# A trunk with a mixture of experts: the two experts of a pair interleaved, further blocks ahead or behind

### What does this kernel compute?

```
def expert_block(xb, e):                 # one block of rows of one expert
    h = silu(xb @ w1[e]) * (xb @ w3[e])  # w1, w3: 1024 x 512
    return h @ w2[e]                     # w2: 512 x 1024
# rows sorted by expert, cut in blocks; out[token] += gate * row, over the token's two experts
x = layer_norm(ALPHA * x + gate2 * out)
```

### What was edited?

The two experts of a pair are worked together, one block each: w1 and w3 of the first, w1 of the second, the turn of the first's hidden rows, w3 of the second, w2 of the first, the turn of the second's, `combine` of the blocks before, the turn of both experts' `pick` rows, w2 of the second. Selection, splitting and gates run once for both blocks. Further blocks of the pair's first expert are worked ahead of this, those of its second expert behind it. The matrices of a pair come in the order w1, w3, w1, w3, w2, w2, in places that follow this order, and the places of the next layer's first units are released accordingly. The core of the diff:

```diff
-FIRST_PLACES = ((FIRST_KEPT, 0, 1), (2, 3, 4), (5, SEVENTH_KEPT, 0), (1, 2, 3))
-PLACES = ((4, 5, 0), (1, 2, 3))
+FIRST_PLACES = ((FIRST_KEPT, 0, 3), (1, 2, 4), (5, SEVENTH_KEPT, 2), (0, 1, 3))
+PLACES = ((4, 5, 2), (0, 1, 3))
+FIRST_STREAM = ((0, 1), (1, 0), (1, 1), (0, 2), (1, 2), (2, 0))
...
+        xe_second = sb("xe_second", [P, KD, BLOCK])
...
+        xes = (xe, xe_second[:])
...
-                        if u == 0:
+                        if u == 2:
                             sp.wait_ge(y_ready, sp.snap(before_last))
                         else:
-                            sp.wait_ge((h1_ready, h3_ready, y_ready)[u - 1], sp.snap(done))
+                            sp.wait_ge({0: h1_ready, 1: h3_ready, 3: y_ready}[u], sp.snap(done))
...
-                def expert_done(e):
-                    n = sp.value_load(blocks_i[0:1, bass.ds(e, 1)], min_val=1, max_val=T // BLOCK)
+                def pair_done(pair):
+                    n = sp.value_load(blocks_i[0:1, bass.ds(2 * pair, 1)], min_val=1, max_val=T // BLOCK)
                     sp.reg_add(done, done, n)
-                def once_read(role):
-                    sp.wait_ge((h1_ready, h3_ready, y_ready)[role], sp.snap(done))
+                    sp.reg_mov(first_done, done)
+                    n = sp.value_load(blocks_i[0:1, bass.ds(2 * pair + 1, 1)], min_val=1, max_val=T // BLOCK)
+                    sp.reg_add(done, done, n)
+                def once_read(q, role):
+                    sp.wait_ge((h1_ready, h3_ready, y_ready)[role], sp.snap(done if q else first_done))
...
-                for n, s in zip(range(1, RING + 1), range(RING)):
+                for s, (e, i) in enumerate(FIRST_STREAM):
                     mixer_left(s, None)
-                    matrix(n // 3, n % 3, s)
+                    matrix(e, i, s)
                 filled(sp, l, ("gather", 1, KD // 2 - 1))
                 sp.dma_start(kept_seventh, w3_v[l, 2]).then_inc(kept_seventh_in, 16)
                 sp.wait_ge(blocks_ready, l + 1)
                 alone(sp)
...
                 with sp.Fori(3, MOE_PAIRS) as pair:
-                    for q in range(2):
-                        expert_done(2 * pair + (q - 2))
-                        for i in range(3):
-                            once_read(i)
-                            matrix(2 * pair + q, i, PLACES[q][i])
-                for e in (EXPERTS - 2, EXPERTS - 1):
-                    expert_done(e)
-                    if e == EXPERTS - 2:
-                        sp.reg_mov(before_last, sp.snap(done))
+                    pair_done(pair - 1)
+                    for q, role in ((0, 0), (0, 1), (1, 0), (1, 1), (0, 2), (1, 2)):
+                        once_read(q, role)
+                        matrix(2 * pair + q, role, PLACES[q][role])
+                pair_done(MOE_PAIRS - 1)
+                sp.reg_mov(before_last, sp.snap(first_done))
...
+                def silu_of(b):
+                    act.wait_ge(hid_ready, b)
+                    act.wait_ge(h1_ready, b + 1)
+                    nc.scalar.activation(silu_e, ps_h1[:, 0:T], ACT.Silu).then_inc(silu_ready, 1)
+                def turned_of(b):
+                    act.wait_ge(turn_ready, b + 1)
+                    nc.scalar.activation(turned[:, 0:2 * P], ps_turn[:, 0:2 * P], ACT.Copy).then_inc(turned_ready, 1)
+                def rows_of(b, q, split_count):
+                    act.wait_ge(y_split, split_count)
+                    act.wait_ge(y_ready, b + 1)
+                    for h in range(2):
+                        nc.scalar.activation(y_two[q * BLOCK:(q + 1) * BLOCK, h * HALF:(h + 1) * HALF],
+                                             ps_y[h * BLOCK:(h + 1) * BLOCK, :], ACT.Copy).then_inc(y_copied, 1)
...
+                def two_experts(pair):
+                    further(pair, 0)
+                    b = act.snap(n_blk)
+                    after = act.snap(b + 1)
+                    split_count = act.snap(3 * act.snap(n_unit) - 2)
+                    silu_of(b)
+                    silu_of(after)
+                    turned_of(b)
+                    rows_of(b, 0, split_count)
+                    turned_of(after)
+                    rows_of(after, 1, split_count)
+                    act.reg_add(n_blk, n_blk, 2)
+                    act.reg_add(n_unit, n_unit, 1)
+                    further(pair, 1)
                 with act.Fori(0, MOE_PAIRS) as pair:
-                    for q in range(2):
-                        expert(pair, q)
+                    two_experts(pair)
...
+                def tokens_of(b, first, q, i=0):
+                    dve.wait_ge(h3_ready, b)
+                    at_s = nc.s_assert_within(first + i * BLOCK, 0, SLOTS)
+                    v.tensor_copy(xes[q], sorted_ch[:, :, bass.ds(at_s, BLOCK)]).then_inc(xe_ready, 1)
...
+                def hidden_of(b):
+                    dve.wait_ge(turn_ready, b)
+                    dve.wait_ge(silu_ready, b + 1)
+                    dve.wait_ge(h3_ready, b + 1)
+                    v.tensor_tensor(hid, ps_h3[:, 0:T], silu_e, ALU.mult).then_inc(hid_ready, 1)
+                def gates_of(u):
+                    dve.wait_ge(pick_turned, u)
+                    v.tensor_reduce(slot_gate[:], ps_h1[:, T:2 * T], AX_X, ALU.add).then_inc(gates_summed, 1)
+                    v.tensor_scalar(picked[:], ps_h1[:, T:2 * T], 0.0, None, ALU.is_gt).then_inc(picked_ready, 1)
...
+                    alone(dve)
+                    with dve.If(n > 1):
+                        with dve.Fori(1, n) as i:
+                            b, u = dve.snap(n_blk), dve.snap(n_unit)
+                            gated_count, hi_count = dve.snap(3 * u - 2), dve.snap(3 * u - 1)
+                            tokens_of(b, first, q, i)
+                            dve.wait_ge(pos_step, dve.snap(dve.snap(n_further) + (l + 1)))
...
+                            rows_picked(POS_LEFT, e, q).then_inc(pick_ready, 1)
+                            split_y(b, u, gated_count, hi_count)
+                            hidden_of(b)
+                            gates_of(u)
+                            dve.reg_add(n_blk, n_blk, 1)
+                            dve.reg_add(n_unit, n_unit, 1)
+                            dve.reg_add(n_further, n_further, 1)
+                    return first
+                def two_experts(pair, loaded=None):
+                    first = further(pair, 0, loaded)
+                    second = dve.value_load(start_i[0:1, bass.ds(2 * pair + 1, 1)], min_val=0, max_val=SLOTS)
+                    b, u = dve.snap(n_blk), dve.snap(n_unit)
+                    after = dve.snap(b + 1)
+                    gated_count, hi_count = dve.snap(3 * u - 2), dve.snap(3 * u - 1)
+                    tokens_of(b, first, 0)
+                    tokens_of(b, second, 1)
+                    dve.wait_ge(pos_step, dve.snap(dve.snap(n_further) + (l + 1)))
+                    for q in range(2):
+                        ins = rows_picked(POS, 2 * pair + q, q)
+                    ins.then_inc(pick_ready, 1)
+                    split_y(b, u, gated_count, hi_count)
+                    hidden_of(b)
+                    hidden_of(after)
+                    gates_of(u)
+                    dve.reg_add(n_blk, n_blk, 2)
+                    dve.reg_add(n_unit, n_unit, 1)
+                    further(pair, 1)
                 after_drain(dve, l, ("gather", 0, KD // 2 - 1))
-                expert(0, 0, (blocks_first, 0))
+                after_drain(dve, l, ("gather", 1, KD // 2 - 1))
+                two_experts(0, (blocks_first, 0))
                 affine(0)
-                expert(0, 1)
                 affine(1)
                 with dve.Fori(1, MOE_PAIRS) as pair:
-                    for q in range(2):
-                        expert(pair, q)
+                    two_experts(pair)
                 alone(dve)
-                b = dve.snap(n_blk)
-                dve.wait_ge(gates_summed, b)
-                dve.wait_ge(y_split, dve.snap(3 * b - 3))
+                b, u = dve.snap(n_blk), dve.snap(n_unit)
+                dve.wait_ge(gates_summed, u)
+                dve.wait_ge(y_split, dve.snap(3 * u - 3))
...
+                def turn_hidden(b):
+                    pe.wait_ge(hid_ready, b + 1)
+                    for c in range(2):
+                        ins = nc.tensor.transpose(ps_turn[:, c * P:(c + 1) * P], hid[:, c * P:(c + 1) * P], ident[:])
+                    ins.then_inc(turn_ready, 1)
+                def turn_picks(u):
+                    pe.wait_ge(pick_ready, u + 1)
+                    for t in range(TT):
+                        ins = nc.tensor.transpose(ps_h1[:, T + t * P:T + (t + 1) * P], pick[:, t], ident[:])
+                    ins.then_inc(pick_turned, 1)
+                def third_product(b, pair, places):
+                    pe.wait_ge(turned_ready, b + 1)
+                    pe.wait_ge(y_copied, 2 * b)
+                    matrix_in(pair, places, 2)
+                    w = place_of(places[2], 2)
```

(153 more changed lines are left out.)

55 lines of the change are left out of this document (7 added, 48 removed).

### What did one profiled run look like?

How to read it: one execution, slowest core, us unless ns; L and a number is a source line. 1 busy time by engine, 2 the same in 40 slices (tenths; PEclk the granted TensorE clock), 3 DMA queues, 4 the chain that set the end, 5 groups by cost and what they waited for, 6 DMA issues and landing times.

```text
span 1274.4 us, 22674 instructions
## 1 busy us (share of the span) xinstructions
PE 1197.9 (94%) x8908; PEld 939.3 (74%) x8909; DVE 685.6 (54%) x1339; ACT 452.7 (36%) x611; POOL 570.7 (45%) x263
## 2 busy tenths in 40 slices
PE   4999999999999999999989999999999899999995
PEld 1999998999987555555558989999999665555552
DVE  2385888554137534443443769893448555343435
ACT  1644334446515111221253442534664131121211
POOL 0998967679930000000037979778899100000000
PEclk9999999999999999999989999999999899999998
DMA  9876675656759999999658557644564699989994
GB/s 372 321 270 247 245 283 200 246 217 260 262 194 425 426 423 427 428 428 429 241 203 351 195 212 286 240 154 176 192 241 170 237 423 418 426 330 427 428 428 177
DMA packets 30588, 384.22 MB, mean 301 GB/s; under 512 B 4592, under 2 KB 4976, under 8 KB 7088
## 3 DMA queue, kind: packets, MB, share of 16 engines
q1 hardware_dynamic: 28528, 371.88, 72.3%
q0 software_dynamic: 1984, 11.27, 2.3%
HBM read 382.09 MB, written 1.05 MB: 301 GB/s over the span
## 4 chain that ended last, share of the span: by engine, by line
PE 83%; DMA 7%; DVE 6%; ACT 2%; issue 1%; POOL 1%; SPq 0%; DVEq 0%; ACTq 0%
PE bank L1546 41%; PE bank L1758 17%; PE bank L1782 9%; PE bank L1543 7%; DMA ring<-in_w 4%; DMA ring<-in_w_in 3%; PE bank L1724 2%; PE bank L1519 2%; DVE bank L964 2%; PE bank L1710 1%; ACT shared L856 1%; PE bank L1770 1%; PE bank L1507 1%; PE bank L1664 1%; PE bank L1795 1%
## 5 line engine op out<-in xcount | busy, mean ns | idle before, releaser
L574 POOL TENSOR_TENSOR w_lo<-ring,w_hi 128x1024 fp32r<-128x1024 f32 x224 | 554.0, 2508 | 402.0 <-DVE shift_ln L1464 270.8
L721 ACT ACTIVATE w_hi<-ring 128x1024 fp32r<-128x1024 f32 x224 | 227.9, 1054 | 343.8 <-PE bank L1546 138.3
L1546 PE MATMUL bank<-u_hi,w_hi 128*128 128x256 f32 x1152 | 331.5, 288 | 8.3 <-DVE ya_lo L1105 3.0
L1546 PE MATMUL bank<-u_hi,w_lo 128*128 128x256 f32 x1152 | 327.8, 285 | 0.0
L1546 PE MATMUL bank<-u_lo,w_hi 128*128 128x256 f32 x1152 | 327.8, 285 | 0.0
L1758 PE MATMUL bank<-ring,shared 128*64 128x256 f32 x2112 | 234.8, 380 | 3.7 <-DMA ring<-in_w 3.7
L1546 PEld LDWEIGHTS bank<-u_hi,w_hi 128*128 128x128 f32 x1152 | 222.7, 193 | 18.1 <-issue 12.1
L1546 PEld LDWEIGHTS bank<-u_lo,w_hi 128*128 128x128 f32 x1152 | 222.8, 193 | 0.8 <-issue 0.8
L1546 PEld LDWEIGHTS bank<-u_hi,w_lo 128*128 128x128 f32 x1152 | 222.6, 193 | 0.0
L1758 PEld LDWEIGHTS bank<-ring,shared 128*64 128x64 f32 x2112 | 154.1, 137 | 92.6 <-issue 15.7
L964 DVE SCALAR_TENSOR_TENSOR bank<-shared,chan_sb,bank 128x256 f32<-128x256 f32 x464 | 183.7, 481 | 0.4
(11 more groups left out here) (235 smaller groups left out, 1485.3 us busy)
## 6 DMA issues: line engine op xcount, KB each, us to landing
ring<-in_w SPq DMA_DIRECT2D x92, 2048.0 KB, 14.6
ring<-in_w_in SPq DMA_DIRECT2D x27, 2048.0 KB, 9.5
ring<-in_w_ada SPq DMA_DIRECT2D x24, 2048.0 KB, 8.2
ring<-in_w_gate SPq DMA_DIRECT2D x12, 2048.0 KB, 8.5
ring<-in_w_branch SPq DMA_DIRECT2D x12, 2048.0 KB, 8.3
shared<-in_w SPq DMA_DIRECT2D x4, 2048.0 KB, 9.8
ring<-in_w_o SPq DMA_DIRECT2D x4, 2048.0 KB, 10.3
shared<-in_rows POOLq DMA_DIRECT2D x3, 1024.0 KB, 5.0
```

The costliest lines, as they stand in the source:

```text
L574: nc.gpsimd.tensor_tensor(w_lo[:, u % RAW, chunk(c), :], w_raw(u)[:, chunk(c), :], w_hi[:, m % 2, chunk(c), :], ALU.subtract).then_inc(w_l ...
L721: nc.scalar.activation(w_hi[:, m % 2, chunk(c), :], w_raw(u)[:, chunk(c), :], ACT.Copy).then_inc(w_hi_ready, 1)
L1546: ins = mm(banks[i][:, j * T:(j + 1) * T], w[:, k, at_m * P:(at_m + 1) * P], a[:, k, :], **flags)
```

### What were the times without the change?

| what | value |
|---|---|
| median of three runs | 1277.78 us (1274.28 to 1278.14) |
| profiled execution, its own time | 1276.34 us |
| its span in the trace | 1274.4 us, granted clock 0.982 |
| PE busy | 1197.9 us (94%) |
| DVE, ACT, POOL busy | 685.6, 452.7, 570.7 us |
| HBM read | 382.09 MB |
| DMA ring<-in_w, 2048.0 KB each | x92, median 14.6 us from issue to landing |
| first expert product of the layers (L1758) | at 410.55 us and at 1037.12 us |
| last product with w2 (L1782) ends | at 645.55 us and at 1259.32 us |

### What was expected?

The stream of matrices was taken as the limit in both mixtures, TensorE close behind. First layer +5.5 us and second layer -1.6 us sum to +3.9 us on about 1277: 1281 us, range 1274 to 1286.

### Faster or slower?

Run time went up by 1.5%.

The changed kernel is slower: 1297.59 us median of four runs (1289.27 to 1303.32), against 1277.96 us for the kernel before, measured beside it. The ratio is 1.0153, 95% interval 1.0093 to 1.0212. The profiled execution took 1297.63 us.

What follows compares the result with a forecast made beforehand.

Steps and rivals of the forecast that it cites:

- the two terms: The mixtures of the two layers: first layer +5.5 us, second layer -1.6 us, net +3.9 us.
- The stream of matrices is the limit, and a pair's saving stays mostly off the path: Both mixtures: six matrices take 29.4 us, TensorE 25.4 us a pair; about 1.5 us saved, mostly off the path.
- A pair takes 23.9 us once interleaved: TensorE, each pair: 13.8 + 2.05 + 7.3 + 0.7 = 23.9 us, about 1.5 less, as turns no longer wait.
- the sum for the second mixture: Second layer's mixture: stream ends 2.6 us earlier, a combine near the end adds about 1 us; net -1.6 us.
- Second layer: minus 1.6 us: Second mixture: TensorE reaches expert 6's further block about 4 us earlier, 2.6 remain, combine costs about 1; net -1.6 us.
- The predicted 1 us for the `combine` between the last two products: End of second mixture: after the last w2 pair lands, a combine lies between the two products, about +1 us.
- First layer: w2 of expert 12 three loads late, plus 5.5 us: First mixture: w2 lands at 585.8, TensorE idles about 8 us, two later pairs save about 1.5 each; +5.5 us.
- The strongest way to the other side, 1272 us: First layer: the stream runs ahead, w2 of expert 12 is not late; each layer saves 3 us, giving 1272 us.

### Why was the prediction right in direction and wrong in size?

The prediction said 1281 us, slower by 4 us, range 1274 to 1286. Measured were 1297.59 us against 1277.96, ratio 1.0153. The direction and one of the mechanisms were right; the size was a fifth of what came. The direction was in part luck: one of the two terms had the wrong sign, and the other was too small.

The main cause of the outcome is twofold. First, w2 of an expert whose further block goes ahead of its pair comes three matrices behind its w3: with only experts 12 and 13 loaded in the old order the ratio fell from 1.0153 to 1.0059, 12 us. Second, TensorE starts the pairs late, because VectorE copies the next pair's tokens only after its scaling of the tokens, its register loads and its tests. With VectorE eased (scaling moved into the first pair, register loads moved or dropped, the first copy no longer behind all of the gathering) and nothing else, the ratio was 1.0083, 9 us less, with an interval that overlaps that of the changed kernel; put on top of the old order it took the ratio from 1.0059 to 0.9993, 8 us and clear of the noise. With both there is no difference from the kernel before. How the second cause divides among scaling, register loads and the wait for the gathering the times don't say: with the scaling moved alone the kernel took 1291.52 us, with all of it 1290.46 us.

Step by step:

- **The stream of matrices is the limit, and a pair's saving stays mostly off the path.** This held once both causes were removed: pairs of 23.8 us instead of 25.45 us made the mixtures only 0.8 and 1.3 us shorter, and the chain of waits went through the matrices twice in each. In the changed kernel itself TensorE fell behind, and the stream paused for it.
- **A pair takes 23.9 us once interleaved.** This step failed, and with it the sum for the second mixture. It added up TensorE's own work (13.8 us for the products with w1 and w3, 2.05 for `combine`, 7.3 for those with w2, 0.7 for turns) and is right for that: 23.80 us were measured with VectorE eased. But it put the wait at the hand-over at nothing and left out VectorE, its sequencer above all. From the gates of one pair to the copy of tokens for the next there are 3.95 us of register loads, tests and the loop's end, only about 2.8 us of them under TensorE's last product, and the copy itself comes on top. In the kernel before VectorE stood for 1.65 us at the same point, from one pair to the next, and that lay wholly under a product; the change put the loads and tests for two experts and two kinds of further blocks in this one place. So a pair took 25.75 us, 0.3 us more than before and not 1.5 less: TensorE stood 1.9 and 1.8 us for turned rows in the two mixtures instead of 10.4 and 10.3, and 10.9 and 13.6 us for the copy of tokens, where before it had stood for none. The two scalings of the tokens (four operations of about 1.2 us) stood at the same point of the first pair, both behind it, where before one lay between the two experts.
- **Second layer: minus 1.6 us.** Wrong in sign; the second mixture grew by 6.7 us, all of it in its first two pairs. The first took 27.86 us instead of 24.35, the second, with the adding of the scaled tokens, 33.40 instead of 29.01, and the rest 1.2 us less than before. In these two TensorE stood 2.56 us for the copy behind the scaling and 2.34 us with no releaser, and each began with slow products (5.36 us for 32 instead of 3.6). The predicted term rested on TensorE reaching expert 6 some 4 us earlier. Counted from the start of the mixture it came 7.5 us later (86.5 us instead of 79.0), so the stream paused for 17.8 us in three places instead of 6.6 us in one. With VectorE eased the first pair took 23.65 us and the mixture 223.5 us instead of 228.9. The predicted 1 us for the `combine` between the last two products was near: from the last wait for a matrix to the end of the last w2 product it took 8.9 us before and 9.7 us after.
- **First layer: w2 of expert 12 three loads late, plus 5.5 us.** The mechanism was right, and so was the price of the wait: TensorE stood 8.5 us for this matrix where about 8 were predicted. The sum around it was mis-sized: the first mixture grew by 10.9 us. Of these 2.2 us were lost ahead of the wait, where nothing was counted (the first pair alone took 28.8 us instead of 24.3); 8.5 us are the wait; 1.4 us are the w2 product behind it, 5.05 us instead of 3.65; and only 1.2 us were saved in all that follows, where two pairs had been counted with 1.5 us each. The mean granted clock was 0.93 between 550 and 600 us, so part of that stretch ran at the lower level of 1.2 GHz, after TensorE had stood for 8.5 us. The matrix landed at 589.64 us, not at 585.8, because the stream had paused for about 4 us between 418 and 478 us; from 530 to 590 us it ran at full rate.
- **The strongest way to the other side, 1272 us.** It supposed that w2 of expert 12 comes in time. With that arranged and VectorE eased the kernel took 1277.58 us, and 1275.48 us when TensorE's first two pairs also had no code for further blocks to jump over. What of its 3 us in each mixture came was 0.8 and 1.3 us, and 3.3 and 1.9 us in the last kernel. The stream took part of the rest, and 4.2 and 3.0 us were lost between the mixtures, in the first case in part at a lower granted clock.

Left out altogether was the start: the first copy of tokens waits for all of the gathering. TensorE stood 2.73 and 2.74 us for it ahead of the two mixtures, and the 32 products behind it took 5.22 and 5.36 us instead of 3.67. With VectorE eased, where the first copy waits for half of the gathering only, TensorE stood 0.82 and 0.44 us and these products took 3.67 and 3.72 us; with the scaling moved and this wait left in, it stood 2.72 and 2.74 us. The first product came 1.3 us later in the first mixture; up to that of the second another 2.6 us were lost. How much of this is due to the change stays open: the stretch from the end of the first mixture to the start of the second took 391.7 us with VectorE eased alone, and 395.7 us with the old order as well.

### What carries over to other kernels?

When two units of work are merged, add up what each engine's sequencer does at the hand-over (register loads, tests, the loop's end), not only the arithmetic; a hand-over that waited for nothing before can become the limit. Look at the first unit by itself, where work done once per layer can stand in the way. When the order of work and the order of loads are changed together, follow the rare path too: a unit that runs ahead of its pair needs its last matrix first, and in a ring a late read is also a late release. Where a stream is the limit, count what delays a release as a loss, and what speeds up an engine as nothing until a wait for the stream is shown to be gone.

### What did the runs show of the hardware?

A program that jumps over code can stand for microseconds at the place where it lands. TensorE stood for up to 3.73 us between the first two pairs of the first mixture, with no releaser, where the code for the further blocks of two experts lies between and is jumped over; with this code left out of the first two pairs its unexplained waits in the first mixture fell from 5.1 to 0.4 us, those in the second from 3.0 to 0.2 us, and the packets of the instruction queue from 64 to 57. That TensorE waits there for instructions to be fetched is argued from this, and not seen. The Trainium skill, in "Advanced Engine Details and Errata", section "ISA Cache", gives a cache line of 16 KB, which is 256 instructions, and only two lines. The packets agree in size (1.05 MB in 64), while no run here shows the lines themselves.

VectorE's sequencer took 0.30 and 0.18 us, about 0.5 us in all, for each register loaded from memory, and 3.95 us for the whole hand-over of a pair. The four loads behind the gates make about half of it. The Trainium skill, on the same page in section "Control Flow Timing", gives about 0.1 us for a compare and branch; in the trace the pieces at the test and at the loop's end are 0.04 to 0.08 us with gaps of up to 0.24 us.

After some waits of a few microseconds the first products ran slowly: 32 products with w1 took 5.36 us in the changed kernel at the start of the second pair of the second mixture, behind a wait of 2.56 us, and 3.62 us the next 32. The granted clock of the stretch from 1050 to 1100 us was 0.93, against 1.00 in the kernel before. Here the wait cost more than its own length. It isn't always so: behind the 3.55 us between the first two pairs of the first mixture the same 32 products took 3.67 us.
